# Attention stages that take two units a step: both score products and both sets of transposes together, then all filler work, then the attention products

### What is the reference?

```python
def causal_block_attention(q, k, v, scale, log_cum=None):
    ...
        s = jnp.einsum('bqhd,bkhd->bhqk', qi, k).astype(jnp.float32) * scale
        ...
        s = jnp.where(mask, s, NEG)
        p = jax.nn.softmax(s, axis=-1)
        return jnp.einsum('bhqk,bkhd->bqhd', p.astype(v.dtype), v)

def hybrid_layer(x, pos, ...):
    ...
    y_a = causal_block_attention(a_q, a_k, a_v, FOX_DH ** -0.5, log_cum)
    y_b = causal_block_attention(q_b, k_b, v_b, (MLA_NOPE + MLA_ROPE) ** -0.5)
    y_c = sliding_window_sink_attention(qc, kc, vc, sinks)
    ...
    merged = jnp.sum(g * proj_br, axis=2)
    return x + merged @ w_out
```

### What does the change do?

The loop of `attend` goes over pairs of units. Within a pair the order is: scores of the first unit, the transposes of the unit two before it, exp of the first; then the same for the second; then four calls of `fill`, one after the other; then the products that are due. Before, each unit had its scores, one `fill`, transposes, exp, one `fill`, a product. In `paired` attentions both scores come first as before, the transposes of one unit, both exps, two fills, the transposes of the other, two fills, and the products. The number of fills per unit is unchanged.

```diff
-        for n, u in enumerate(heads + [None] * (deep + 1)):
-            new = []
-            if u:
-                new = [u] if not paired else heads[n:n + 2] if n % 2 == 0 else []
-            for v in new:
+        every = heads + [None] * (deep + 1)
+        for at in range(0, len(every), 2):
+            two = every[at:at + 2]
+            both_scored = [u for u in two if u] if paired else []
+            for v in both_scored:
                 scores(v)
-            if u:
-                if pend1 and "mix" in u:
-                    pend1[-1]["exp"] = u["mix"](pend1[-1])
-                pend1.append(u)
-            elif "mix" in heads[-1] and len(pend1) == deep:
-                heads[-1]["exp"] = heads[-1]["mix"](heads[-1])
-            fill()
-            if len(pend1) > (deep if u else 0):
-                turn(pend1[0])
-                pend2.append(pend1.pop(0))
-            for v in new:
-                exp(v)
-            fill()
-            if len(pend2) > (1 if u else 0):
-                product(pend2.pop(0))
-            if late and next(late[0], "end") == "end":
-                late.pop(0)
+            for n, u in enumerate(two):
+                if u and not paired:
+                    scores(u)
+                if u:
+                    if pend1 and "mix" in u:
+                        pend1[-1]["exp"] = u["mix"](pend1[-1])
+                    pend1.append(u)
+                elif "mix" in heads[-1] and len(pend1) == deep:
+                    heads[-1]["exp"] = heads[-1]["mix"](heads[-1])
+                if paired and n == 1:
+                    fill()
+                    fill()
+                if len(pend1) > (deep if u else 0):
+                    turn(pend1[0])
+                    pend2.append(pend1.pop(0))
+                for v in (both_scored if paired and n == 0 else [u] if u and not paired else []):
+                    exp(v)
+            for _ in range(1 if paired else len(two)):
+                fill()
+                fill()
+            for u in two:
+                if pend2:
+                    product(pend2.pop(0))
+                if late and next(late[0], "end") == "end":
+                    late.pop(0)
```

### What does the profiler show before the change?

How to read it: one execution, slowest core, us unless ns; L and a number is a source line. 1 busy time by engine, 2 the same in 40 slices (tenths; PEclk the granted TensorE clock), 3 DMA queues, 4 the chain that set the end, 5 groups by cost and what they waited for, 6 DMA issues and landing times. The chain is left out here.

```text
span 2763.7 us, 40735 instructions
## 1 busy us (share of the span) xinstructions
PE 2667.6 (97%) x15744; PEld 2216.9 (80%) x15744; DVE 1553.8 (56%) x3335; ACT 1139.5 (41%) x2522; POOL 129.8 (5%) x140
## 2 busy tenths in 40 slices
PE   8999999999999999999999999999998899999998
PEld 7879979899988877878877677888786657788887
DVE  5365656655546555655678463443567875533446
ACT  3345332543333443343435553332355564432333
POOL 1001000000100100000013000000003300000000
PEclk9999999999999999999999999999999899999999
DMA  3201212222220221223321122232231102232333
GB/s 131 83 26 56 63 37 86 58 73 85 88 81 28 67 58 55 84 62 94 96 85 56 43 84 88 95 97 96 88 93 44 48 1 77 85 99 95 96 95 96
DMA packets 115265, 205.33 MB, mean 74 GB/s; under 512 B 13824, under 2 KB 23680, under 8 KB 114944
## 3 DMA queue, kind: packets, MB, share of 16 engines
q1 hardware_dynamic: 114064, 200.14, 23.7%
q10 hardware_dynamic: 1008, 2.59, 0.3%
HBM read 200.51 MB, written 2.10 MB: 73 GB/s over the span
## 5 line engine op out<-in xcount | busy, mean ns | idle before, releaser
L2348 PE MATMUL pp<-Hh,wh 128*128 128x512 f32 (+1 forms) x2336 | 865.6, 371 | 34.4 <-DVE Hl L1892 15.6
L2350 PE MATMUL pp<-Hh,wl 128*128 128x512 f32 (+1 forms) x2336 | 806.0, 345 | 0.0
L2349 PE MATMUL pp<-Hl,wh 128*128 128x512 f32 (+1 forms) x2336 | 806.0, 345 | 0.0
L1861 DVE TENSOR_TENSOR wl<-raw,wh 128x512 fp32r<-128x512 f32 (+2 forms) x738 | 481.7, 677 | 411.9 <-ACT wh L1660 400.9
L1660 ACT ACTIVATE wh<-raw 128x512 fp32r<-128x512 f32 (+2 forms) x774 | 451.4, 605 | 352.9 <-PE pp L2350 292.4
L2348 PEld LDWEIGHTS pp<-Hh,wh 128*128 128x128 f32 x2336 | 446.9, 191 | 122.1 <-issue 23.2
L2349 PEld LDWEIGHTS pp<-Hl,wh 128*128 128x128 f32 x2336 | 447.8, 192 | 55.3 <-issue 6.2
L2350 PEld LDWEIGHTS pp<-Hh,wl 128*128 128x128 f32 x2336 | 446.4, 191 | 52.4
L2348 PE MATMUL pp<-Yh,wh 128*128 128x512 f32 (+1 forms) x1222 | 453.5, 371 | 3.0 <-DVE wl L1861 1.8
L2350 PE MATMUL pp<-Yh,wl 128*128 128x512 f32 (+1 forms) x1222 | 435.8, 357 | 0.0
L2349 PE MATMUL pp<-Yl,wh 128*128 128x512 f32 (+1 forms) x1222 | 435.7, 357 | 0.0
(11 more groups left out here) (279 smaller groups left out, 2806.0 us busy)
## 6 DMA issues: line engine op xcount, KB each, us to landing
raw<-in_w SPq DMA_DIRECT2D x698, 256.0 KB, 2.6
raw<-in_w SPq DMA_DIRECT2D x36, 192.0 KB, 2.4
raw<-in_w SPq DMA_DIRECT2D x40, 128.0 KB, 2.0
out<-X SPq DMA_DIRECT2D x8, 256.0 KB, 2.0
con<-in_con SPq DMA_DIRECT2D x1, 1513.0 KB, 6.6
X<-in_x SPq DMA_DIRECT2D x2, 528.0 KB, 6.0
X<-in_x ACTq DMA_DIRECT2D x2, 528.0 KB, 6.8
Z<-in_p ACTq DMA_DIRECT2D x2, 512.0 KB, 3.2
```

What stands on the lines that cost most here:

```text
L1861: e.tensor_tensor(part("wl", j), landing(j), part("wh", j).bitcast(F), ALU.subtract).then_inc(*dve.up("split", j))
L2348: e.matmul(it.ps, wh, xh, start=it.first, stop=False)
L2349: e.matmul(it.ps, wh, xl, start=False, stop=False)
L2350: e.matmul(it.ps, wl, xh, start=False, stop=it.end).then_inc(*pe.up())
```

### What were the times without the change?

| | before |
|---|---|
| time, median of 3 runs | 2764.42 us (2761.56 to 2770.17) |
| span of the profiled execution | 2763.7 us |
| PE busy | 2667.6 us, 97% |
| DVE busy | 1553.8 us, 56% |
| ACT busy | 1139.5 us, 41% |
| PE in three attention stretches: 128 to 220, 295 to 425, 2000 to 2300 us | 87.59 of 92, 123.99 of 130, 273.67 of 300 us |

### Did it help?

Run time went up by 3.8%.

The changed kernel takes 2870.08 us (median of 4 runs, 2863.38 to 2881.14) against 2762.99 us for the kernel before on the same chip: a ratio of 1.0382, with a 95% interval of 1.0363 to 1.0400. That is 107 us more. The profiled execution spans 2861.6 us, 97.9 us more than the profile before. The granted TensorE clock is nearly the same in the two profiles (0.983 after, 0.984 before), so next to nothing of the 97.9 us is the clock. The four timed runs of the changed kernel had 0.977 to 0.983, and the lower the clock the longer the run (2863.4 us at 0.983, 2868.8 at 0.982, 2871.4 at 0.980, 2881.1 at 0.977), while the kernel before had 0.985 to 0.987 in the timings beside the experiments. At 3 us for 0.001, some 10 of the 107 us may be the clock; that is an estimate.

A forecast was written before the change was run, and what follows sets the result against it. TensorE was taken as the bound, busy 2667.6 of 2763.7 us; 88 pairs at about 0.9 us add 80 us, and fewer switches may return some 10 us, giving 2835 us, range 2782 to 2885 us.

The forecast's parts named there:

- the sum: Whole kernel: 88 pairs at about 0.9 us, 80 us more, with some 10 us perhaps returned by fewer switches.
- The step that carried the sum: Within a pair, the second transposes wait for DVE's copy behind its pass over new scores; about 0.9 us a pair.
- bank 4: Both transpose sets of a pair share this bank; the second waits for the first's copy, idling TensorE 0.6 us for short units.
- 0.9 us for each of 72 pairs: First two attentions of layers 0 and 1 (40 and 32 pairs): TensorE idles about 0.9 us a pair.
- 0.6 us for a short pair: Short units: DVE's pass and copy take about 0.9 us, TensorE has about 0.3 us of work, so it idles 0.6 us.
- 1.0 us for one with 528 keys: Wide units: some 2 us on DVE against 0.60 us on TensorE, plus a bank 5 wait; put at 1.0 us.
- Paired attentions and the units of layer 3 with ACT as copier: Paired attentions keep fills between transposes; 24 pairs of layer 3 have ACT as copier; nothing counted for either.
- The differential attention: Its 8 pairs were counted at about 0.9 us each, for second transposes waiting on DVE's copy.
- Switches between float32 work and fillers: On TensorE, fewer such switches may return some 10 us.
- the way to the other side: Some 400 fewer TensorE switches, less 25 us of waits, would end at 2750 us; chance of faster 0.06.
- The hidden cost of 0.1 us a switch: Each switch between float32 work and fillers costs TensorE about 0.1 us while DVE's backlog is short.
- the first term: Close transposes in 88 pairs of layers 0, 1, 3 and the differential attention: about 0.9 us each, 80 us.

### Why was the prediction right, and where its terms were off?

The kernel got slower by 107 us; 72 us were predicted (2835 us, range 2782 to 2885), with 0.88 on slower. The mechanism that the sum was built on holds, but undoing it gave back only 42 of the 107 us; as much came from a term that the sum did not have.

- **Main cause: in its order of matmuls, TensorE now meets, with no filler in front, work that needs a copy or a drain just begun on DVE or ACT.** TensorE was busy 97% of the time before and 94% after, with the same matmuls; its idle time grew from 96.1 to 174.4 us. Two things have this effect, worth 40 to 50 us each: the two units' transposes stand close together (putting fills between them made the changed kernel 42 us faster), and the products and block outputs of two units are bunched behind them (put alone into the kernel before, this cost 52 us). Idle time in front of transposes until a copy of transposed tiles was done went from 46.4 to 98.0 us, added over the matmul and weight-load rows of TensorE.
- **The step that carried the sum, second transposes waiting for DVE's copy behind its pass over new scores, was right.** The trace shows such a pair: the first unit's scores end, DVE passes over them for 0.43 us, copies the first unit's transposed tiles, and the second unit's first transpose starts 0.98 us after the first unit's last one, with the matmul row idle for 0.47 us of it. Two independent edits undo it. With two of the four fills put back between the transposes of the two units the kernel took 2827.7 us (42 us better). With the order left alone but both copies of the first unit given to ACT, and a bank of its own to the second unit in layers 2 and 3, it took 2830.0 us (40 us better). In the four attentions of layers 0 and 1 that are not paired, the extra 44.2 us fell to 10.6 and 9.8 us. The Trainium skill, page "PSUM — Partial Sum Buffer", section "PSUM bank collisions raise a hardware error", asks for semaphores by bank and quadrant, not by address; the waits met here guard the very columns that are written next, so they would stand by either, and no run here tells the two apart. Swapping the copiers of whole tiles alone gave back 19 us, and 9 of the 44.2 in those four attentions; with the first unit's small tile copied by ACT too, the 35 us left there fell to 9.8. So bank 4, which the prediction named for short units, was not the whole wait: the small tile in bank 5 is transposed first, and 25 us came back only with it.
- **Its size was too large for these pairs.** 0.9 us for each of 72 pairs, 65 us, was predicted; 44.2 us came, 0.61 us a pair, and 34 of it, 0.47 us a pair, by this wait. The 0.9 us did not follow from the prediction's own terms either: 0.6 us for a short pair and 1.0 us for one with 528 keys, which 16 of the 72 are, make 0.7 us.
- **A term was missing: products and block outputs bunched behind the pair.** The prediction had only the transposes in its sum. Each product used to come one unit late; now it needs a copy of the same step, and a block's last product, its drain and the next block's first product follow each other. In the dilated attention of layer 2 the product bank's drain (L2154) stood behind a weight split on DVE (L1869), which itself waited for ACT, and TensorE waited 2.42 us in one place (timeline of the changed kernel: start us, duration us, idle before):

```profile
1627.15 0.40 PE L2358 MATMUL pp<-Yh,wl 128*128 128x512 f32 x1
...
1628.41 0.69 DVE L1869 TENSOR_TENSOR wl<-raw,wh 128x512 fp32r<-128x512 f32 x1 [2.17 <-ACT wh L1668]
1629.13 0.69 DVE L2154 TENSOR_TENSOR PT<-pp,PT 128x512 f32<-128x512 f32 x1
...
1629.97 1.55 PE L2451 MATMUL pp<-PT,Z 128*64 128x128 f32 x12 [2.42 <-DVE PT L2154]
```

  With the bunching alone put into the kernel before, it took 2818.2 us, 52 us more. That bunching is tighter than the change's (one fill in front instead of four, or of two in paired attentions), so its price in the change may be lower. In the four attentions it is the same, though: 9.9 us with the bunching alone, 10.6 and 9.8 us left in the changed kernel when the other wait was gone.
- **Paired attentions and the units of layer 3 with ACT as copier were counted at nothing; only the windowed ones cost nothing (-0.9 and -0.1 us).** The dilated one cost 16.6 us, and layer 3 21.2 us, where 7 us were counted. Layer 3 took 158.5 us before and stayed at 179.7 to 180.7 us when fills went between the transposes, when the waits were taken away and when the products were bunched in the kernel before; with products one unit late and both fills behind each unit's transposes it took 164.2 us. The grouped products are therefore enough for its whole cost, but the transposes close together may be so too: with products a whole step later it took 182.4 us, at a lower clock.
- **The differential attention cost 17.5 us, 7 were counted.** Its two maps a unit need banks and DVE passes that a block's output steps now precede; 10 us of it are scores waiting for a DVE pass. That those output steps are the cause was read from the trace and not tried apart from the products: with both bunched in the kernel before, the stage cost 10.2 us. Up to 5 of the 17.5 us are the clock (13.7 us at the lower level against 3.4).
- **Switches between float32 work and fillers, the way to the other side and a gain of 10 us in the sum, brought nothing.** The hidden cost of 0.1 us a switch is not there: in the first six attentions of the kernel before, the second filler behind a transpose starts 0.235 us after it (median of 209), and a transpose is followed by another after 0.109 us and a filler by another after 0.122 us, which makes 0.231. The fillers' 20.7 us less, from start to start, are time of the score products that is now booked to the transposes. No order with fewer switches was faster than the kernel before.
- **The parts do not simply add.** With both fills behind the transposes of each unit, and nothing else changed, the kernel took 2795.8 us (+30), and 22 of these 30 us in the four attentions in which the change costs 44.2; yet with products bunched as well and only the second unit's transposes behind fills, these four cost 10.6 us and the whole kernel 2827.7 us (+62). And with products a step later in the changed kernel, which leaves out a wait on bank 5, products were back at 121.3 us, but the kernel took 2869.7 us, because from start to start transposes took 19.6 us and fillers 14.2 us more. Up to 15 us of that is the clock (0.978 against 0.983); which engine passes on the rest, in each attention, stays open.

The total came out inside the range because the first term was too large and the missing ones were not in the sum: the close transposes brought 40 to 42 us where 80 were counted, and about 50 us of bunching were counted at nothing. That part was luck.

### What carries over to other kernels?

Where one engine is the bound and others serve it in order, what counts is how much ready work stands between an instruction that fills a buffer and the next that needs it emptied or copied; grouping like work and putting the filler last took that distance away and cost 3.8% here. Before two units share a step, go through each buffer that both use (here two PSUM banks, and the bank of products) and ask in which engine's queue the release stands, and behind what.

### What did the runs show that I had not expected?

- One wait gone came back as another: taking 60 us from transposes moved the time by 40 us, and taking 27 us from products moved it by nothing. In both kernels a lower clock took a part (0.979 and 0.978 in their profiles, 0.983 in that of the change).
- TensorE's modelled busy time rose by 19.6 us with the same matmuls, so idle time alone (+78.3 us) understates the loss.
- Time from start to start puts the 0.43 us of a 512-column score product on the fillers when they stand behind it and on the transposes when these do. Over the nine attentions that looks like 20.7 us won by fillers, and is nothing.
- In both traces a group of four transposes of 128x128 float32 lasts 0.60 us (L2415 before, L2423 after). So each costs about 0.11 us of pace ((0.60 - 0.27) / 3, and 0.12 us from 339.00 to 339.12 in the changed kernel), not the 0.28 us that its mean duration shows.
- Transposes placed right behind scores, with both fills behind them, cost 30 us even one unit at a time, with no products bunched.
